# Wider modulation pieces in a two-layer trunk kernel, spread along the first mixer, with alternated first splits and filled waits

## What was changed

Modulation pieces become 1024 columns wide, cut into eight tiles of 128 rows: the same 512 KB in each buffer, and one VectorE step for each instead of two. Beside the first mixer 17 of the 24 tiles stand next to steps 3 to 25 of the input projection and 7 next to the quarters of the output projection (`ADA_AT`). The split of the first turned activations alternates with the first three weight splits on ScalarE and VectorE. The reduction of the pieces 6 to 9 moves from before the second half of the output projection to the wait between the two halves of the next turn, and their columns are taken after `between_layers`. `keep_busy` issues matmuls whose result is not used: at the start, in the second layer's turn, and after each such turn.

```diff
--- before.py
+++ after.py
@@ -88,21 +88,29 @@
-ADA_BESIDE = [(n, q) for n in (4, 5, 7, 8, 6, 9) for q in range(4)]
-ADA_STEPS = {4: (3, 8), 5: (7, 12)}
-LATE_ADA = [(0, 10), (0, 11)] + [(1, n) for n in range(12)]
+ADA_BESIDE = [(n, k) for n in (4, 6, 8) for k in range(8)]
+ADA_AT = [3, 4, 5, 6, 7, 8, 9, 10, 11, 12, 13, 15, 17, 19, 21, 23, 25, 28, 30, 32, 35, 35, 35, 35]
+def ada_beside(s):
+    return [tile for tile, at in zip(ADA_BESIDE, ADA_AT) if at == s]
+ADA_STEPS = {4: (8, 12), 5: (10, 14)}
+LATE_ADA = [(0, 10)] + [(1, n) for n in range(0, 12, 2)]
 LATE_PLACE = {p: n for n, p in enumerate([(1, 4), (1, 5), (1, 10), (1, 11), (0, 10), (0, 11)] +
                                          [(1, n) for n in (0, 1, 2, 3, 6, 7, 8, 9)])}
-LATE_AFTER = [4 + n * (PASS_Q - 9) // (4 * len(LATE_ADA)) for n in range(4 * len(LATE_ADA))]
+LATE_AFTER = [4 + n * (PASS_Q - 9) // (8 * len(LATE_ADA)) for n in range(8 * len(LATE_ADA))]
 def late_quarters(t):
-    return [(LATE_ADA[n // 4], n % 4) for n, at in enumerate(LATE_AFTER) if at == t]
+    return [(LATE_ADA[n // 8], n % 8) for n, at in enumerate(LATE_AFTER) if at == t]
 TURNS = 4 * 6
@@ -115,17 +123,20 @@
 def plan():
-    for n in range(4):
-        for q in range(4):
-            yield ("ada", 0, n), q
+    for n in (0, 2):
+        for k in range(8):
+            yield ("ada", 0, n), k
     for l in range(L):
         for s in range(4 * len(W_IN)):
-            if l == 0 and 0 <= s - AHEAD < len(ADA_BESIDE):
-                n, q = ADA_BESIDE[s - AHEAD]
-                yield ("ada", 0, n), q
+            if l == 0:
+                for n, k in ada_beside(s):
+                    yield ("ada", 0, n), k
             yield ("in", l, s // 4), s % 4
-        for n, q in OUT_FIRST + OUT_LAST:
+        for i, (n, q) in enumerate(OUT_FIRST + OUT_LAST):
             yield ("out", l, n), q
+            if l == 0:
+                for n, k in ada_beside(28 + i):
+                    yield ("ada", 0, n), k
         if l == 0:
             for i in range(len(GROUPS)):
                 for q in range(4):
@@ -238,11 +249,8 @@
         hidden = part(7168, NT, NC)
         htmp = part(5120, 2, NC)
-        acc0 = [part(at, NC) for at in (4096, 4608, 6144, 6656)]
-        acc9 = part(8192, NC)
-        acc56 = grow[:, 1, :].rearrange("p (a b) -> p a b", a=2)
-        acc78 = grow[:, 2, :].rearrange("p (a b) -> p a b", a=2)
-        acc1 = part(0, len(LATE_ADA), NC)
+        ada_at = {0: part(4096, D), 2: part(6144, D), 4: part(6144, D), 6: grow[:, 1, :], 8: grow[:, 2, :]}
+        acc1 = part(0, 2 * len(LATE_ADA), NC)
         ytmp0 = part(6144, D)
         ytmp1 = part(8192, D)
         ngb = part(9216, 4, D)
@@ -297,7 +305,7 @@
             kind, l, n = p
             if kind == "ada":
-                return ada_w[l].rearrange("(k p) n -> p k n", p=P)[:, 2 * q:2 * q + 2, n * NC:(n + 1) * NC]
+                return ada_w[l, q * P:(q + 1) * P, n * NC:(n + 2) * NC]
             if kind == "in":
                 at = W_IN[n][1]
                 return w_in[l].rearrange("(k p) n -> p k n", p=P)[:, 2 * q:2 * q + 2, at:at + NC]
@@ -391,9 +399,7 @@
         def early_acc(n):
-            if n in (7, 8):
-                return acc78[:, n - 7, :]
-            return acc0[n % 4] if n < 5 else acc9 if n == 9 else acc56[:, n - 5, :]
+            return ada_at[n // 2 * 2][:, (n % 2) * NC:(n % 2 + 1) * NC]
         def gw_load(eng, n):
@@ -409,7 +415,7 @@
             for r, (p, q) in enumerate(PLAN):
                 if r >= RAW:
                     sync.wait_ge(sem("raw_used"), r - RAW + 1)
-                wide = p[0] == "ffn" and GROUPS[p[2]][0] == "down"
+                wide = p[0] == "ada" or p[0] == "ffn" and GROUPS[p[2]][0] == "down"
                 sync.dma_start(raw_slot(r, wide), source(p, q)).then_inc(sem(f"raw_loaded{r % RAW}"), 16)
             def expert_load(e, q, free):
@@ -497,6 +503,7 @@
             stabilisers(0)
             pool.wait_ge(sem("x_added"), 2)
+            pool.wait_ge(sem("ada_taken"), 7)
             gate_row_loads(0, 1, 1, 0)
             gate_row_loads(1, 0, 0, 1)
             gate_row_loads(1, 1, 2, 3)
@@ -557,10 +564,6 @@
                 act.wait_ge(sem(f"raw_loaded{r % RAW}"), 16 * (r // RAW + 1))
                 hi_quarter(raw[:, r % RAW, :], w, w - SPLIT + 1 if w >= SPLIT else None)
-            def ahead(p):
-                for q in range(AHEAD):
-                    plan_quarter(p, q)
             def root(dst, src, n, scale):
                 nc.scalar.activation(dst, src, ACT.Sqrt, bias=eps[:, 0:1], scale=scale).then_inc(sem("root_done"), 1)
@@ -607,7 +610,7 @@
                                                    bias=0.0, scale=mixA[:, k:k + 1])
                     ins.then_inc(sem("hT_hi_done"), 1)
-            def split_turned(scale, bias, banks, taken=None):
+            def split_turned(scale, bias, banks, taken=None, beside=None):
                 if taken is not None:
                     act.wait_ge(sem(taken[0]), taken[1])
@@ -624,6 +627,8 @@
                     after(ins)
                     nc.scalar.activation(hT_hi[:, 2 * b:2 * b + 2, :], htmp[:, b % 2, :].rearrange("p (k n) -> p k n", k=2),
                                          ACT.Copy).then_inc(sem("hT_hi_done"), 1)
+                    if beside is not None:
+                        beside(b)
             act.wait_ge(sem("c_loaded"), 16)
@@ -809,8 +814,9 @@
                         ins.then_inc(sem("sT_hi_done"), 1)
-            ahead(("in", 0, 0))
-            split_turned(lambda k: modA[:, 0, k:k + 1], lambda k: modcol[:, k:k + 1], FRONT, ("ada_taken", 4))
+            plan_quarter(("in", 0, 0), 0)
+            split_turned(lambda k: modA[:, 0, k:k + 1], lambda k: modcol[:, k:k + 1], FRONT, ("ada_taken", 4),
+                         lambda b: plan_quarter(("in", 0, 0), b + 1) if b < AHEAD - 1 else None)
             mixer(0)
             for q in range(PASS_Q):
                 extras(dense, q)
@@ -971,13 +973,15 @@
             turns = [0]
-            def split_turned():
+            def split_turned(beside=None):
                 for b in range(4):
                     turns[0] += 1
                     dve.wait_ge(sem("hT_hi_done"), turns[0])
                     nc.vector.tensor_tensor(hT_lo[:, 2 * b:2 * b + 2, :], htmp[:, b % 2, :].rearrange("p (k n) -> p k n", k=2),
                                             hT_hi[:, 2 * b:2 * b + 2, :], ALU.subtract).then_inc(sem("hT_lo_done"), 1)
+                    if beside is not None:
+                        beside(b)
             def split_mixed(l, half, banks):
@@ -990,25 +994,16 @@
                                                              mixA[:, k:k + 1], hT_hi[:, k, :], ALU.mult, ALU.subtract)
                     ins.then_inc(sem("hT_lo_done"), 1)
-            def ada_acc(l, n):
-                if (l, n) in LATE_ADA:
-                    return acc1[:, LATE_PLACE[l, n], :]
-                return early_acc(n)
-            def ada_sum(l, n, q):
-                acc = ada_acc(l, n)
-                r = RAW_AT[("ada", l, n), q]
+            def ada_sum(l, n, k):
+                acc = part(LATE_PLACE[l, n] * NC, D) if (l, n) in LATE_ADA else ada_at[n]
+                r = RAW_AT[("ada", l, n), k]
                 dve.wait_ge(sem(f"raw_loaded{r % RAW}"), 16 * (r // RAW + 1))
-                v = raw_slot(r, False)
-                for j in range(2):
-                    k = 2 * q + j
-                    if k == 0:
-                        ins = nc.vector.tensor_scalar(acc, v[:, j, :], cact[:, k:k + 1], None, ALU.mult)
-                    else:
-                        ins = nc.vector.scalar_tensor_tensor(acc, v[:, j, :], cact[:, k:k + 1], acc, ALU.mult, ALU.add)
-                    if j == 0:
-                        after(ins)
+                v = raw_slot(r, True)
+                if k == 0:
+                    ins = nc.vector.tensor_scalar(acc, v, cact[:, k:k + 1], None, ALU.mult)
+                else:
+                    ins = nc.vector.scalar_tensor_tensor(acc, v, cact[:, k:k + 1], acc, ALU.mult, ALU.add)
                 ins.then_inc(sem("raw_used"), 1)
                 dve.wait_ge(sem("raw_used"), r + 1)
@@ -1208,8 +1203,8 @@
                         for m, (_, at) in ADA_STEPS.items():
                             if s == at:
                                 ada_take(m)
-                        if 0 <= s - AHEAD < len(ADA_BESIDE):
-                            ada_sum(0, *ADA_BESIDE[s - AHEAD])
+                        for tile in ada_beside(s):
+                            ada_sum(0, *tile)
                     else:
                         for m, (piece, bank, g, gain, at) in enumerate(LATE_ROWS_1):
@@ -1231,35 +1226,44 @@
                 for i in range(NT):
                     nc.vector.tensor_tensor(heads(xn[:, i, 0:NC]), heads(xn[:, i, 0:NC]),
                                             wide(small[:, 24 + 4 * i:28 + 4 * i]), ALU.mult).then_inc(sem("att_ready"), 1)
```

(79 more changed lines are left out.)

## The computation

```python
c_act = jax.nn.silu(c)
for i in range(DEPTH):
    mod = c_act @ ada_w[i] + ada_b[i]                 # [1, 1024] @ [1024, 6144]
    sh1, sc1, g1, sh2, sc2, g2 = jnp.split(mod, 6, axis=-1)
    h = rmsnorm(x, norm_g[i, 0]) * (1.0 + sc1[:, None]) + sh1[:, None]
    proj = h @ w_in[i]                                # [256, 1024] @ [1024, 3592]
    ...                                               # attention heads, mLSTM heads
    y = mixed @ w_out[i]
    x = x + g1[:, None] * rmsnorm(y, norm_g[i, 1])
    h = rmsnorm(x, norm_g[i, 2]) * (1.0 + sc2[:, None]) + sh2[:, None]
    y = swiglu(h, ...) if i % 2 == 0 else moe_swiglu(h, ...)
    x = x + g2[:, None] * rmsnorm(y, norm_g[i, 3])
return x
```

## The kernel as it stood

| | |
|---|---|
| median of 3 runs | 1607.68 us (1605.12 to 1608.77) |
| profiled execution | 1610.4 us, span 1608.6 us, mean granted clock 0.966 |
| PE busy | 1514.5 us (94%) |
| DVE busy | 1352.8 us (84%) |
| ACT busy | 1114.4 us (69%) |
| DMA | 506 MB, mean 315 GB/s |
| chain that ended last | PE 84%, DVE 11%, ACT 3% |

### Profiler output for the unedited kernel

One profiled execution on the slowest core, in us unless ns is written; L12 is line 12 of the kernel. 1 busy time (PEld: TensorE's weight loads), 2 busy tenths in 40 slices (PEclk: granted clock), 3 DMA queues, 4 the chain that ended last, 5 costly groups with the idle time before them and its releaser, 6 DMA issues.

```text
span 1608.6 us, 22852 instructions
## 1 busy us (share of the span) xinstructions
PE 1514.5 (94%) x7293; PEld 1263.7 (79%) x7293; DVE 1352.8 (84%) x1573; ACT 1114.4 (69%) x1396; POOL 34.6 (2%) x47
## 2 busy tenths in 40 slices
PE   3898889999999995999999999999999999999996
PEld 2786777888798874888888888888888888888884
DVE  6898677888766754989999989989989999999996
ACT  3465553444445745888888888888888888888874
POOL 1000000000000001000000000000000000000100
PEclk8899989999989996999999999999999999999998
DMA  9986388999825434999999999999999999999980
GB/s 348 383 282 209 105 298 289 334 328 329 291 81 176 138 105 157 366 385 364 395 383 366 395 380 366 397 381 368 395 373 369 396 378 371 395 360 376 397 343 28
DMA packets 226595, 506.00 MB, mean 315 GB/s; under 512 B 16962, under 2 KB 17220, under 8 KB 226532
## 3 DMA queue, kind: packets, MB, share of 16 engines
q1 hardware_dynamic: 219360, 485.55, 83.7%
q0 software_dynamic: 4224, 13.75, 2.3%
q10 hardware_dynamic: 2948, 5.90, 1.0%
HBM read 498.05 MB, written 7.09 MB: 314 GB/s over the span
## 4 chain that ended last, share of the span: by engine, by line
PE 84%; DVE 11%; ACT 3%; issue 1%; DMA 1%; SPq 0%; DVEq 0%; ACTq 0%
PE PS L1519 26%; PE PS L1521 26%; PE PS L1520 26%; PE PS L1524 3%; DVE w_lo L949 3%; PE PS L1830 2%; DVE area L1009 1%; DVE grow L1009 1%; DMA raw<-in_ada_w 1%; DVE area L1051 1%; ACT xn L572 1%; DVE area L1096 0%; DVE xs L1099 0%; ACT w_hi L552 0%; ACT area L622 0%
## 5 line engine op out<-in xcount | busy, mean ns | idle before, releaser
L949 DVE TENSOR_TENSOR w_lo<-raw,w_hi 128x1024 fp32r<-128x1024 f32 x604 | 722.4, 1222 | 121.2 <-ACT w_hi L552 103.3
L552 ACT ACTIVATE w_hi<-raw 128x1024 fp32r<-128x1024 f32 x604 | 630.3, 1058 | 245.0 <-PE PS L1521 239.0
L1519 PE MATMUL PS<-w_hi,hT_hi 128*128 128x512 f32 x1280 | 507.8, 397 | 19.7 <-DVE area L1051 7.3
L1520 PE MATMUL PS<-w_lo,hT_hi 128*128 128x512 f32 x1280 | 502.6, 393 | 0.0
L1521 PE MATMUL PS<-w_hi,hT_lo 128*128 128x512 f32 x1280 | 502.4, 393 | 0.0
L1519 PEld LDWEIGHTS PS<-w_hi,hT_hi 128*128 128x128 f32 x1280 | 243.1, 190 | 72.9 <-issue 14.2
L949 DVE TENSOR_TENSOR w_lo<-area,w_hi 128x1024 fp32r<-128x1024 f32 x224 | 266.4, 1220 | 22.3 <-ACT w_hi L552 17.4
L1521 PEld LDWEIGHTS PS<-w_hi,hT_lo 128*128 128x128 f32 x1280 | 242.8, 190 | 51.6
L1520 PEld LDWEIGHTS PS<-w_lo,hT_hi 128*128 128x128 f32 x1280 | 243.0, 190 | 49.6 <-issue 0.2
L552 ACT ACTIVATE w_hi<-area 128x1024 fp32r<-128x1024 f32 x224 | 233.2, 1061 | 32.6 <-PE PS L1521 32.4
L1519 PE MATMUL PS<-w_hi,sT_hi 128*128 128x512 f32 x560 | 222.7, 398 | 0.9 <-DVE sT_lo L1276 0.9
(11 more groups left out here) (229 smaller groups left out, 1008.5 us busy)
## 6 DMA issues: line engine op xcount, KB each, us to landing
raw<-in_moe_w SPq DMA_DIRECT2D x448, 512.0 KB, 5.9
area<-in_moe_w SPq DMA_DIRECT2D x224, 512.0 KB, 5.6
raw<-in_ada_w SPq DMA_DIRECT2D x96, 512.0 KB, 5.9
raw<-in_ffn_w SPq DMA_DIRECT2D x84, 512.0 KB, 5.0
raw<-in_w_in SPq DMA_DIRECT2D x56, 512.0 KB, 5.2
raw<-in_w_out SPq DMA_DIRECT2D x16, 512.0 KB, 3.6
ye_rows_dram<-area ACTq DMA_DIRECT2D x8, 512.0 KB, 6.7
grow<-in_ada_b POOLq DMA_DIRECT2D x4, 512.0 KB, 7.7
```

The lines of the kernel that those rows point to most:

```text
L552: nc.scalar.activation(w_hi[:, w % SPLIT, :], src, ACT.Copy).then_inc(sem("hi_ready"), 1)
L949: nc.vector.tensor_tensor(w_lo[:, w % SPLIT, :], src, w_hi[:, w % SPLIT, :], ALU.subtract).then_inc(sem("raw_used"), 1)
L1519: nc.tensor.matmul(dst, a_hi, b_hi, start=start, stop=False, skip_group_check=True)
L1520: nc.tensor.matmul(dst, a_hi, b_lo, start=False, stop=False, skip_group_check=True)
```

## On the chip

New time over old: 0.9921, so faster.

The change made the kernel faster by 0.8%: 1595.82 us (median of five runs, 1589.68 to 1598.22) against 1607.68 us, a ratio of 0.9921 with a 95% interval of 0.9896 to 0.9945. The forecast was 1586 us.

What follows compares the result with a forecast made beforehand. VectorE was taken to bound the start until 38.8 us and the first input projection, then TensorE and token norms. Terms 3.5 + 12 - 1.3 + 3.5 + 4 = 21.7 us gave 1586 us, range 1577 to 1596.

Steps and rivals of the forecast that it cites:

- A 1024-wide step of VectorE costs 1.28 us: Modulation pieces on VectorE: one 1024-wide step takes about 1.28 us, in place of two 512-wide steps of 0.75 us.
- The wider step shortens the sums at the start by 3.5 us, and the first matmul comes that much earlier: Start: the sums after the last DMA wait shrink by 13 x 0.25, about 3.5 us with the zero-step pair.
- The better clock gives 1.5 us at the first matmuls: First matmuls, clock 0.50 in 46 to 52 us: filled waits raise the granted clock, counted as 1.5 us.
- The alternated splits give nothing: Start: nothing counted, since VectorE does less first but ScalarE gets two weight splits in its way.
- The projection loses 12 us of at most 15: First input projection: VectorE loses 14 us; at most 15 us can go, 12 counted as TensorE takes over near the end.
- The tile ahead of the mLSTM weights costs 1.3 us: Behind the first input projection: the modulation tile put before the mLSTM weights gives back 1.3 us.
- The last four tiles are free, and the moved reduction gives 3.5 us: Before the output's norms: last four tiles free; 16 small matmuls of 3.47 us leave the chain for a wait, 3.5 us.
- The dense part starts 2 us quicker by the better clock: Start of the dense part, clock 0.59 in 208 to 214 us: filled waits raise the clock, counted as 2 us.
- 0.5 us in the second layer: Second layer: 0.5 us counted in the terms for clock and filled waits.
- The danger that the prediction named: Tail sums and added matmuls delay both layers' turned projection, first projection bound by TensorE and weight stream: about 1612 us; slower 0.02.

## Afterwards

### Why the prediction was right in direction and short in size

**The main cause of the measured gain is the time that VectorE no longer spends beside the first input projection.** That stretch, from its first matmul to the scaling of the attention heads, fell from 103.8 to 94.2 us, and this 9.6 us is the largest term of the 12.2 us between the two traces. With the narrow steps (two of 512 columns for each tile) and the old dense placement (one tile beside each of the steps 3 to 26 of the projection) put back, and all else of the change kept, it took 101.8 us, so 7.6 of the 9.6 us are due to these two; TensorE waited 9.9 us for VectorE before, 2.7 us after, and 11.3 us with both put back. The two measures replace each other: with the placement alone put back it took 97.5 us, with the narrow steps alone 95.6 us.

In the whole kernel less of it is left. The spread costs up to 4.6 us right behind the projection, and with both put back the first norm of the mixer's output came only 2.0 us later (183.33 us for 181.31 us, and 189.47 us before), since the start was 2.2 us earlier there and the stretch behind the projection 3.4 us shorter. That kernel took 1598.96 us, 0.9944 of before (0.9928 to 0.9961), which is not clear of the 0.9921 (0.9896 to 0.9945) of the whole change.

Step by step:

- *A 1024-wide step of VectorE costs 1.28 us.* Right: 1.279 us, for 2 x 0.749 us. The Trainium skill (VectorE: DVE Perf Modes, section The TRN2 errata — SBUF-src ops pay a fixed extra latency per instruction) says that operations read from SBUF pay a fixed extra per instruction, which one large tile pays once. The trace agrees: doubling the columns added 0.53 us to 0.75 us.
- *The wider step shortens the sums at the start by 3.5 us, and the first matmul comes that much earlier.* This step failed. The sums did end 3.3 us earlier (35.5 us for 38.8 us), but that the size fits is luck: with narrow steps and the rest of the change they ended at 36.7 us, so the width gave 1.2 us. And the first matmul did not move (46.62 for 46.48 us). The six filling matmuls were counted as a gain in clock and never as a cost; they stand in TensorE's order ahead of the reduction, ran from 31.3 to 39.1 us, and held it until 39.08 us. Without them the first matmul came at 44.28 us and the 2.2 us lasted through the mixer. They hold it only when TensorE is slow: with narrow steps, where the clock was full from 28.4 to 38.7 us, the fillers stayed and the first matmul came at 44.40 us.
- *The better clock gives 1.5 us at the first matmuls.* Nearly: the clock from 46 to 52 us was 0.50 before and 0.72 after, and 87 matmuls for 78 in the first 12 us are worth some 1.1 us. The six fillers did not earn it, since without them the first 12 us had 86 matmuls. Two more fillers stand behind the reduction, and no run left them out.
- *The alternated splits give nothing.* Nothing shows: from the columns that the reduction gives VectorE to the first matmul it took 5.6 us in both.
- *The projection loses 12 us of at most 15.* Right in its mechanism, too large in size: 9.6 us, the gain in clock included. The prediction let 12 of the 14 us of saved VectorE work arrive; TensorE still waits 2.7 us for VectorE there, and its clock still falls (0.81 in 118 to 124 us).
- *The tile ahead of the mLSTM weights costs 1.3 us.* The place was right, the price was not. From the scaling of the heads to the second group of mLSTM matmuls it took 8.4 us before and 13.0 us after. With all tiles back in the projection it took 8.4 us (9.6 us with narrow steps as well), and with only that tile moved 10.1 us. TensorE's wait ahead of the first group is 0.2 us with all tiles in the projection, 1.7 us with that tile moved, and 3.0 us in the kernel after. Behind the 3.0 us the clock is 0.80 and then 0.63: the 16 small matmul instructions of the first group took 4.13 us instead of 2.26 us. The Trainium skill (TensorE: Matmul & The Clock Gate, section What's actually happening) describes a clock that is held at half unless the engine has been busy; this row agrees, with the fall behind a wait of 3.0 us.
- *The last four tiles are free, and the moved reduction gives 3.5 us.* The tiles are free: from the second group of mLSTM matmuls to the first norm of the output it took 27.5 us with them there and with all tiles in the projection. Before it took 30.8 us, 3.2 us more, and the reduction took 3.47 us of that stretch's chain. That fits, though no run put the reduction back alone.
- *The dense part starts 2 us quicker by the better clock.* Right: from the last norm of the mixer to the end of the first dense chunk 40.8 us for 42.8 us. Without the two fillers behind the turn it took 42.3 us. The reductions in the wait alone keep nothing: the clock is 0.50 in 190 to 196 us while they run. They are not quite free there either: they take 5.80 us at that clock, and with the fillers the first dense matmul begins 8.1 us behind the last norm, for 7.4 us before. The chunk itself then takes 32.7 us for 35.4 us.
- *0.5 us in the second layer.* Nothing measurable: 27.0 us before, 27.05 us after, 27.4 us without the fillers, from the last norm to the copy of the turned expert rows.

The forecast was 21.7 us, the traces show 12.2 us. The start gave none of its 3.5 us (3.6 us missing, as the first matmul came 0.1 us later), the projection and its clock 9.6 of 13.5 us (3.9 us missing), and the output projection lost 1.3 us where a gain of 2.2 us was forecast (3.5 us missing), while 1.5 us more than forecast arise in the later part, which varies that much.

The danger that the prediction named was partly there. It was sums behind the projection and added matmuls that delay the work there, with a projection not bound by VectorE after all. Sums and matmuls did delay the path, by 4.6 us behind the projection and 2.2 us at the start, but the projection was bound by VectorE as forecast, so the sum stayed a gain. The spread of the tiles, taken alone, brought nothing in all: with the tiles not spread the kernel took 1594.73 us, 0.9915 of before (0.9898 to 0.9931), for 0.9921 (0.9896 to 0.9945). It gains 3.3 us in the projection and pays 4.6 us behind it.

### What to carry to other kernels

A matmul that only keeps TensorE busy stands in the engine's order like any other: put it where the next real work is known to come later, and check in the timeline that the work behind it does not start late, also when the clock is low. When work is moved from a bound engine's stretch into the next one, price the wait it makes for TensorE and what the clock does behind that wait, not only the moved operation. Two measures that relieve the same engine in the same stretch are not added: undo each alone and both together before crediting either. And read what they bring at a moment well behind the stretch too, since the next stretch can take part of it back.

### What the runs showed of the hardware

A wait of TensorE of 3.0 us was followed by half clock: the clock was 0.80 in 142 to 148 us and 0.63 in 148 to 154 us, and the 16 small matmul instructions right behind the wait took 4.13 us. With the wait cut to 1.7 us they took 2.89 us, and with 0.2 us 2.26 us. The same wait of 3.0 us in two of the other kernels gave 4.04 and 4.21 us.

At the start the windows of after show a clock of 1.00 from 28 us on, while 16 small matmul instructions beginning at 27.89 us took 3.57 us and the same ones at 39.08 us took 1.84 us. The trace has no clock record ahead of 36.4 us, and there the windows show 1.00. The lengths of the matmuls tell the rate: a filler pass began every 0.85 us until 35.7 us, and every 0.43 us from 36.5 us on, right behind the first record, which is of full clock.
